# Quadrant products, paired heads and moved copies in a transformer block of mLSTM, Fox attention, RWKV-7 and PEER

## The diff under test

Four edits. The RWKV state S2 keeps only the two diagonal 64x64 blocks of a pair (128 partitions x 64), so its update, the output from it and the input to the solve become 64x64 products on the matching rows and columns, and VectorE updates it with one instruction on 256 columns in place of four with a mask. The product with the values is done for two heads at once, in odd steps, the heads alternating between the two halves of the output partitions. The semaphore values that follow from it are adapted. In the q/k projection, the copies of items 3 and 4 move behind the forward and backward gate scans, and those of items 5, 6 and 7 behind the last gate operation (before: 2 to 5 ahead of the scans, 6 and 7 behind each).

```diff
@@ -242,7 +242,7 @@
 
         VZ = at("VZ", [P, NPAIR, NCH, 2, CH_T], F32, A0 + 8192)
         ZS = at("ZS", [P, NPAIR, RN], F32, A0 + 45056)
-        S2 = at("S2", [P, NPAIR, P], F32, A0 + 47104)
+        S2 = at("S2", [P, NPAIR, RN], F32, A0 + 47104)
         YT = at("YT", [P, 4, S], F32, A0 + 90112)
         YC = at("YC", [P, 4, S], F32, A0 + 94208)
         LG1 = at("LG1", [P, D], F32, A0 + 24576)
@@ -769,7 +769,7 @@
             def f_pt(h):
                 act.wait_ge(sem("fpt_mm"), h + 1)
                 if h >= 2:
-                    act.wait_ge(sem("fo_mm"), h - 1)
+                    act.wait_ge(sem("fo_mm"), h // 2)
                 nc.scalar.copy(fpt[:, h % 2, :], PS[:, 4, 0:384]).then_inc(sem("fpt_ready"), 1)
 
             for k, (_, _, dst, adds, _) in enumerate(INVERSE):
@@ -789,7 +789,7 @@
 
             def yf_high(half):
 
-                act.wait_ge(sem("fo_mm"), 4 * half + 4)
+                act.wait_ge(sem("fo_mm"), 2 * half + 2)
                 nc.scalar.copy(YFH[:, 2 * half:2 * half + 2, :].rearrange("p c s -> p (c s)"), PS[:, 5, :]).then_inc(
                     sem("yfh_ready"), 1)
 
@@ -1425,17 +1425,18 @@
                     last = tp(PS[:, 4, k * P:(k + 1) * P], fp[:, h % 2, k * P:(k + 1) * P], ident[:, :])
                 last.then_inc(sem("fpt_mm"), 1)
 
-            def f_values(h):
-                wait("fpt_ready", h + 1)
-                if h == 4:
+            def f_values(c):
+                wait("fpt_ready", 2 * c + 2)
+                if c == 2:
                     wait("yfl_ready", 1)
-                b = 64 * (h % 2)
                 for t in range(NT):
                     for sb in range(t + 1):
                         k = 0 if t == 0 else 1 + sb
-                        last = mm(PS[b:b + 64, 5, (h // 2 % 2) * S + t * P:(h // 2 % 2) * S + (t + 1) * P],
-                                  fv[:, sb, h * FD:(h + 1) * FD], fpt[:, h % 2, k * P:(k + 1) * P], start=(sb == 0),
-                                  stop=(sb == t))
+                        for h2 in range(2):
+                            h = 2 * c + h2
+                            last = mm(PS[64 * h2:64 * h2 + 64, 5, (c % 2) * S + t * P:(c % 2) * S + (t + 1) * P],
+                                      fv[:, sb, h * FD:(h + 1) * FD], fpt[:, h2, k * P:(k + 1) * P], start=(sb == 0),
+                                      stop=(sb == t))
                 last.then_inc(sem("fo_mm"), 1)
 
             def inverse_step(k, half):
@@ -1478,7 +1479,7 @@
                         rows = slice(64 * h2, 64 * h2 + 64)
                         dst = PS[rows, 0, q * 64:(q + 1) * 64]
                         if c:
-                            mm(dst, CR[:, q, c, 0, :], S2[:, q, rows], start=True, stop=True)
+                            mm(dst, CR[rows, q, c, 0, :], S2[rows, q, :], start=True, stop=True)
                         last = mm(dst, PK[:, c, h2, q, 0:64], UV[:, c, q, rows], start=(c == 0), stop=True,
                                   skip_group_check=True)
                 last.then_inc(sem("z_mm"), 1)
@@ -1499,12 +1500,17 @@
                 wait("u_ready", c + 1)
                 if c < NCH - 1:
                     for q in range(NPAIR):
-                        last = mm(PS[:, 2, q * P:(q + 1) * P], BKT[:, c, q, :], UV[:, c, q, :], start=True, stop=True)
+                        for h2 in range(2):
+                            rows = slice(64 * h2, 64 * h2 + 64)
+                            last = mm(PS[rows, 2, q * 64:(q + 1) * 64], BKT[:, c, q, rows], UV[:, c, q, rows], start=True,
+                                      stop=True)
                     last.then_inc(sem("su_mm"), 1)
                 if c:
                     for q in range(NPAIR):
-                        mm(PS[:, 1, q * 64:(q + 1) * 64], S2[:, q, :], CR[:, q, c, 1, :], start=(q == 0), stop=True,
-                           skip_group_check=True)
+                        for h2 in range(2):
+                            rows = slice(64 * h2, 64 * h2 + 64)
+                            mm(PS[rows, 1, q * 64:(q + 1) * 64], S2[rows, q, :], CR[rows, q, c, 1, :], start=(q == 0),
+                               stop=True, skip_group_check=True)
                 for q in range(NPAIR):
                     for h2 in range(2):
                         rows = slice(64 * h2, 64 * h2 + 64)
@@ -1526,7 +1532,8 @@
                 if h % 2 == 0:
                     solve(h // 2)
                 gate_part(24 + h)
-                f_values(h)
+                if h % 2:
+                    f_values(h // 2)
 
             def fox_item(c):
 
@@ -1778,8 +1785,7 @@
             mu, ka = VEC["mu"], VEC["k_a"]
             V.tensor_scalar(ST[:, 48:48 + RW_CHUNKS], vec[:, mu:mu + RW_CHUNKS], -1.0, 1.0, ALU.mult, ALU.add)
             V.tensor_scalar(ST[:, 100:104], vec[:, ka:ka + 4], -1.0, 1.0, ALU.mult, ALU.add)
-            for m in range(2, 6):
-                qk_copy(m)
+            qk_copy(2)
             wait("log_act", 3)
             for d in range(2):
                 f, i_ = GR[:, 2 * d + 1, :], GR[:, 2 * d, :]
@@ -1792,11 +1798,13 @@
                 link(V.tensor_tensor(GA[:, 4 + d, :], i_, GA[:, 2 + d, :], ALU.subtract))
                 link(V.tensor_tensor_scan(GA[:, 6 + d, order], GA[:, 4 + d, order], GA[:, 4 + d, order], 0.0, ALU.max,
                                           ALU.bypass))
-                qk_copy(6 + d)
+                qk_copy(3 + d)
             V.tensor_tensor(GA[:, 0:2, :], GA[:, 2:4, :], GA[:, 6:8, :], ALU.add)
             link(V.tensor_copy(GRS[0:MH, :, :], GA[:, 6:8, :]))
             V.tensor_tensor(GRS[32:32 + MH, :, :], GA[:, 6:8, :], plain(GRS[0:MH, :, :]), ALU.subtract).then_inc(
                 sem("m_ready"), 1)
+            for m in range(5, 8):
+                qk_copy(m)
             for g in range(2):
                 used(FIRST["v"] + 4 * g + 3)
                 for t in range(NT):
@@ -2168,14 +2176,12 @@
             def next_state(c):
 
                 wait("su_mm", c + 1)
-                sums = PS[:, 2, :].rearrange("p (q n) -> p q n", n=P)
+                sums = PS[:, 2, 0:NPAIR * RN].rearrange("p (q n) -> p q n", n=RN)
                 if c:
                     link(V.tensor_tensor(sums, S2[:, :, :], sums, ALU.add))
                     wait("y_mm", c + 1)
-                for q in range(NPAIR):
-                    last = V.scalar_tensor_tensor(S2[:, q, :], sums[:, q, :], GL[:, q, c:c + 1], blk_ones[:, :],
-                                                  ALU.mult, ALU.mult)
-                last.then_inc(sem("s_ready"), 1)
+                V.tensor_tensor(S2[:, :, :], sums, GL[:, :, c:c + 1].broadcast_to([P, NPAIR, RN]), ALU.mult).then_inc(
+                    sem("s_ready"), 1)
                 wait("s_ready", c + 1)
 
             for h in range(FH):
```

## The computation

```python
def mlstm_mixer(xn, w_in, b_gates, head_norm, w_out):
    u = xn @ w_in
    q, k, v, o, g = jnp.split(u, ...)
    ...
    h_fwd = mlstm_scan(q, k, v, g[0], g[1])
    h_bwd = flip(mlstm_scan(flip(q), flip(k), flip(v), flip(g[2]), flip(g[3])))
...
# forgetting attention, for each head and block of 128 queries
        p = jax.nn.softmax(s, axis=-1).astype(v.dtype)
        outs.append(jnp.einsum('bhqk,bhkd->bhqd', p, v[:, :, :q1]))
...
# RWKV-7, for each token
    def frame_step(state, inp):
        r_t, w_t, k_t, v_t, kk_t, a_t = inp
        sa = jnp.einsum('bhij,bhj->bhi', state, -kk_t)
        state = (state * w_t[:, :, None, :] + sa[..., None] * (kk_t * a_t)[:, :, None, :]
                 + v_t[..., None] * k_t[:, :, None, :])
        return state, jnp.einsum('bhij,bhj->bhi', state, r_t)
```

## Baseline

| | |
|---|---|
| median of 3 runs | 1432.41 us (1431.23 to 1434.76) |
| profiled execution | 1431.23 us, span 1429.5 us |
| mean granted TensorE clock | 0.992 |
| TensorE matmul busy | 1394.0 us (98%) |
| VectorE / ScalarE / GpSimd busy | 924.8 / 873.3 / 779.9 us |
| HBM | 256.63 MB moved by DMA, mean 180 GB/s |

### One profiled run, no edit

How to read it: one execution, slowest core, us unless ns; L and a number is a source line. 1 busy time by engine, 2 the same in 40 slices (tenths; PEclk the granted TensorE clock), 3 DMA queues, 4 the chain that set the end, 5 groups by cost and what they waited for, 6 DMA issues and landing times.

```text
span 1429.5 us, 28592 instructions
## 1 busy us (share of the span) xinstructions
PE 1394.0 (98%) x9422; PEld 1222.3 (86%) x9422; DVE 924.8 (65%) x1967; ACT 873.3 (61%) x1496; POOL 779.9 (55%) x350
## 2 busy tenths in 40 slices
PE   7999999999999999899999999999999999999997
PEld 6878888888897777789999999999998888888886
DVE  3784882214754644536999469999977766655555
ACT  5575775446656646556666768888874444444443
POOL 6876899877755514787999977767640000000000
PEclk9999999999999999999999999999999999999999
DMA  6633556545443312655554556655558776655552
GB/s 207 203 117 131 193 195 204 186 162 181 149 136 132 119 45 83 208 189 169 176 185 167 191 170 190 199 194 195 189 195 313 273 237 238 207 190 191 189 188 93
DMA packets 75352, 256.63 MB, mean 180 GB/s; under 512 B 8472, under 2 KB 8856, under 8 KB 75032
## 3 DMA queue, kind: packets, MB, share of 16 engines
q1 hardware_dynamic: 64192, 231.76, 49.2%
q10 hardware_dynamic: 11096, 24.00, 4.7%
HBM read 244.72 MB, written 11.01 MB: 179 GB/s over the span
## 4 chain that ended last, share of the span: by engine, by line
PE 57%; POOL 19%; issue 14%; DVE 5%; ACT 3%; POOLq 0%; DMA 0%; ACTq 0%; DVEq 0%
PE PS L1079 50%; POOL WL L403 19%; PE PS L1635 2%; PE PS L1457 1%; ACT WH L462 1%; PE PS L1416 0%; PE PS L1436 0%; DVE GA L1793 0%; DMA fbias<-fox_bias 0%; DVE H L1983 0%; DVE XS L2259 0%; DVE GA L1792 0%; DVE BK L1997 0%; PE PS L1363 0%; DVE PS L1971 0%
## 5 line engine op out<-in xcount | busy, mean ns | idle before, releaser
L403 POOL TENSOR_TENSOR WL<-RAW,WH 128x1024 fp32r<-128x1024 f32 x306 | 755.4, 2482 | 270.0 <-ACT WH L462 189.9
L1079 PE MATMUL PS<-XHL,WH 128*128 128x256 f32 x2528 | 463.5, 285 | 4.3 <-POOL WL L403 1.9
L953 ACT CAST WH<-RAW 128x1024 fp32r<-128x1024 f32 x252 | 264.8, 1051 | 245.5 <-PE PS L1079 221.1
L1079 PEld LDWEIGHTS PS<-XHL,WH 128*128 128x128 f32 x2528 | 394.9, 192 | 10.9 <-issue 7.5
L1079 PE MATMUL PS<-XHL,WL 128*128 128x256 f32 x1264 | 358.3, 284 | 0.0
L462 ACT CAST WH<-RAW 128x1024 fp32r<-128x1024 f32 x184 | 191.5, 1049 | 107.3 <-PE PS L1079 98.2
L1079 PEld LDWEIGHTS PS<-XHL,WL 128*128 128x128 f32 x1264 | 243.0, 192 | 0.0
L2427 DVE TENSOR_TENSOR WL<-RAW,WH 128x1024 fp32r<-128x1024 f32 x128 | 156.8, 1225 | 126.2 <-ACT WH L953 126.1
L1079 PE MATMUL PS<-WH,CL 128*128 128x512 f32 x512 | 202.5, 396 | 0.0
L1079 PE MATMUL PS<-WL,CH 128*128 128x512 f32 x512 | 200.4, 391 | 0.0
L1079 PE MATMUL PS<-WH,CH 128*128 128x512 f32 x512 | 199.2, 389 | 0.0
(11 more groups left out here) (407 smaller groups left out, 2003.7 us busy)
## 6 DMA issues: line engine op xcount, KB each, us to landing
RAW<-weights SPq DMA_DIRECT2D x438, 512.0 KB, 3.5
gates_rest<-stage ACTq DMA_DIRECT2D x32, 272.0 KB, 4.6
stage<-gates_rest ACTq DMA_DIRECT2D x32, 272.0 KB, 4.4
H<-x SPq DMA_DIRECT2D x2, 512.0 KB, 4.7
LG<-rows ACTq DMA_DIRECT2D x2, 512.0 KB, 6.8
LB<-rows ACTq DMA_DIRECT2D x2, 512.0 KB, 9.3
x<-H ACTq DMA_DIRECT2D x1, 1024.0 KB, 6.1
HY<-x ACTq DMA_DIRECT2D x1, 1024.0 KB, 13.5
```

The costliest lines, as they stand in the source:

```text
L403: nc.gpsimd.tensor_tensor(WL[:, slot, :], RAW[:, slot, :], plain(WH[:, slot, :]), ALU.subtract).then_inc(w_lo, 1)
L953: nc.scalar.copy(WH[:, slot, :], RAW[:, slot, :]).then_inc(w_hi, 1)
L1079: last = mm(dst, a, b, start=start and k == 0, stop=stop and k == len(pairs) - 1)
```

## A guess before measuring

TensorE was taken to bound the recurrence stage and, near the start, to be what the stage waits for. From 1432.4 us, less 4.9 in the recurrence, plus 3.2 at the start, gave 1430.7 us, between 1426.5 and 1434.0.

## On the chip

New time over old: 1.0093, so slower.

The changed kernel takes 1443.66 us (median of six, 1440.44 to 1449.08) where the kernel before takes 1432.18 us (median of six) in the same comparison: ratio 1.0093, 95% interval 1.0070 to 1.0115. The ratio stands for about 13 us, the two medians are 11.5 us apart; all ten executions of the changed kernel on record ran from 1440.44 to 1450.76 us, with a median of 1446.2 us. Its profiled execution took 1449.63 us (span 1447.9 us, mean granted TensorE clock 0.984), the second longest of the ten, against 1431.23 us (span 1429.5 us, 0.992) before, so this trace shows a larger loss than the medians do. The time went in two places.

The account below looks back on a forecast made before the run.

Parts of the forecast that it names:

- the step that counted nothing: Products into the solve, in the recurrence: said to alternate column halves already, so no saving or cost was counted.
- The savings in the recurrence: Recurrence stage: 2.1 us from state update and output from the state, 2.8 us from the values, 4.9 us less in all.
- one term too large: Value products in the recurrence: two heads alternating halves overlap, 0.9 us a pair instead of 1.6, 2.8 us over four pairs.
- The update and the output from the state: Recurrence: as eight 64x64 products each, both fall to about 0.61 us, 0.48 and 0.23 us less, three times, 2.1 us.
- The start: q/k projection: eighth item waits for item 3's copy behind the first scan; TensorE stops about 3.7 us, about 3.2 us stays.
- The other side as named: Rival: halves do not overlap, only 2.1 us saved; whole 3.7 us stall also delays a weight transfer; about 1435 us, no separate chance.

## Afterwards

### Why the prediction was wrong

The prediction forecast 1430.7 us, most likely no change beyond 0.3%, as 4.9 us saved in the recurrence less 3.2 us lost at the start. The kernel became 0.93% slower (interval 0.70% to 1.15%).

- **The main cause: the step that counted nothing.** The prediction said that the products into the solve already alternate between column halves, so that nothing changes in them. They did change: with the state kept as 64 rows, each product from the state contracts over 64 rows and stands between two that contract over 128. The step of eight and eight products went from 1.26 us to 4.1 us, in three chunks, 8.5 us in all. Each run of products of one row shape took 0.26 us, whether it held one product or two. Three orders of the same products, each with the q/k copies in their old place, show it: one by one, the step took 4.1 us and the kernel 1440.6 us; two and two, 2.1 us and 1431.68 us; all 64-row ones first, 1.23 us and 1429.07 us. So the order alone cost 11.5 us: 8.6 us in the three steps themselves, the rest in what follows them. The cause is the order of the shapes, not the shapes. That the target was written by the one product and accumulated by the next is not it either: it was so before too, at 0.06 us a product, and in the changed kernel the passage from a 128-row product to the next 64-row one, which writes another target, costs the same 0.26 us. The Trainium skill, page "TensorEngine Tiling (Array Packing)", section Tiling Modes, states that changing the tiling mode, other than moving between tiles of one mode, drains TensorE; the three orders agree with it, at 0.26 us a run.

- **What followed from it: the clock.** The prediction took every product at full clock. In the profiled changed kernel the granted clock fell to 0.50 (1.2 GHz) behind each of the three slow steps, for about 7 us each, though TensorE is shown as busy; the attention scores behind the step took 1.58 us instead of 0.85. A chunk took 16.74 us; with all 64-row products first it took 10.87 us, and of the difference of 5.87 us the slow step is 2.88 us, so the half clock is about 3.0 us. It does not fall every time: with the copies put back, one step in three was followed by a fall in the profile, while none was in the other two orders, nor in the kernel before. The spread of the changed kernel goes with the clock: an execution at a mean clock of 0.993 took 1440.44 us, one at 0.984 took 1449.63 us. The Trainium skill, page "TensorE: Matmul & The Clock Gate", Part 1, describes these two levels and says that recent activity picks between them. The stretches at 1.00 and 0.50 agree with the two levels; the busy time of the profile does not show less activity ahead of these falls, as TensorE counts as busy for all of the slow step.

- **The savings in the recurrence: direction right, one term too large.** The update and the output from the state fell to 0.61 us as forecast (from 1.09 and 0.84 us). For the values the prediction counted 0.7 us a pair, from 1.6 to 0.9 us. Two heads did take 0.81 us, but before, the second head's last products ran among those into the solve: the two steps took 1.73 us together, where 0.80 and 1.26 us alone would be 2.06. So the pair really cost 1.27 us, and saves 0.46 us; only the fourth pair, with no such products behind it, saves 0.8 us. With all 64-row products first a chunk came down from 12.07 to 10.87 us, and the kernel with that order and the old place of the copies was 0.31% faster than before (interval 0.20% to 0.43%), near 4 us, where the prediction had forecast 4.9 us for the recurrence with the order as it is.

- **The start: mechanism right, one term left out.** The prediction said that the eighth q/k item would wait about 3.7 us for the copy of item 3 behind the first scan, and that the earlier scans would buy nothing. The wait was 3.96 us, released by that copy; both of its ends came earlier than forecast, at 37.4 and 41.3 us in place of 38.3 and 42.0. What it left out is that the clock then stands at half for the item behind the idle stretch, 5.3 us for 2.9. The moved copies alone, on the kernel before, delayed the next stage by 4.7 us and made the kernel 3.9 us slower by the medians (ratio 1.0034, interval 1.0022 to 1.0045, that is 3.2 to 6.4 us) against the 3.2 us forecast. So 3.2 us is at the edge of the interval, and some of what the half clock added was given back later. The gate work ended 9 us earlier and nothing on TensorE started earlier for it.

- **The other side as named** (no overlap between column halves, and a weight transfer that the stall makes late, 1435 us) did not happen: the halves do overlap, and TensorE waited for no transfer behind the stall. Most of the loss came from a step that was not in the sum at all.

What stays open: why the clock falls behind one slow step and not behind the next, equal one. No run isolated it. The profiles are one execution of each kernel, so how often it falls is known only from the mean clocks: with the copies in their old place 0.988 to 0.991 in four executions of the one-by-one order, 0.993 or 0.994 in seven with all 64-row products first.

### What to carry to other kernels

When some products of an interleaved sequence go from 128 to 64 rows of contraction, read the order of shapes, not only the sizes: group the products of one row shape, here worth 11.5 us for the same work. Products that are regrouped and add into one bank need a look at the flag that starts a sum: here it went to the first pair alone. A copy that frees a PSUM bank for TensorE belongs ahead of a scan that nobody on TensorE waits for yet, and a wait of TensorE as long as this one (3.96 us) is to be priced with the half clock behind it, here 2.4 us.

### What the runs showed of the hardware that was not expected

- A run of one or two float32 products of one row shape (64 output and 64 moving columns) between runs of the other took 0.26 us; one 64x64 product and two concurrent ones cost the same.
- TensorE counted as busy for all of 3.9 us in the slow step (33 records) and the clock still fell behind it: busy time in the profile is no sign that the clock is safe.
- Two 64x64 products on different rows and columns write one PSUM bank without slowing each other: eight of them (sixteen records) took 0.61 us into one bank, as they did for the solve, where the two halves write two banks.
- Column halves also overlap across different kinds of products: one head's values and the products of the other column half shared 0.33 us in the kernel before.
- VectorE's gate work goes with what GpSimd does at the time: the same scan took 2.71 us at 38.10 us, with GpSimd busy for all of 3.90 us, and its like for the other direction 0.68 us at 44.44 us, behind the end of GpSimd's work at 42.97 us. GpSimd had run dry because the stalled TensorE held up ScalarE's next cast by 8.40 us. This, besides the order of the copies, is why the gate work ended 9 us earlier; no run separates the two.
